# The z gate of the mixers: sigmoid from exp and ln on ScalarE in place of an add and a reciprocal on VectorE

## What was changed

The sigmoid becomes exp(-ln(1 + exp(-z))). VectorE holds exp(-z) down to at most 1e18 with one `tensor_scalar` in place of the add and the reciprocal. ScalarE then takes ln with a bias of one (after its copy of the turned keys), and exp with scale -1 (after the copies of the step before's outputs, ahead of the softmax). VectorE's multiply with `ps_z` moves behind the four operations that give the softmax its maximum.

```diff
+EXP_MOST = 1.0e18
...
+            pool.memset(one[:], 1.0).then_inc(one_ready, 1)
...
                     act.activation(k_t[:, j], ps_a[:, 2 * P:3 * P], ACT.Copy).then_inc(q_ready, 1)
+                    if opening:
+                        act.wait_ge(one_ready, 1)
+                    act.wait_ge(z_min_done, n + 1)
+                    act.activation(silu[:], silu[:], ACT.Ln, bias=one[:]).then_inc(z_ln_done, 1)
                     if c % 2 == 1 and not (last and c == NT - 1):
...
                         outputs(g if c else g - 1, (c - 1) % NT, first and c <= 2)
+                    act.wait_ge(z_ln_done, n + 1)
+                    act.activation(silu[:], silu[:], ACT.Exp, scale=-1.0).then_inc(z_sig_done, 1)
                     act.wait_ge(max_ready, n + 1)
...
                     dve.wait_ge(z_exp_done, n + 1)
-                    do(dve.tensor_scalar(silu[:], silu[:], 1.0, None, ALU.add))
-                    do(dve.reciprocal(silu[:], silu[:]))
-                    dve.tensor_tensor(silu[:], ps_z[:], silu[:], ALU.mult).then_inc(z_used, 1)
+                    dve.tensor_scalar(silu[:], silu[:], EXP_MOST, None, ALU.min).then_inc(z_min_done, 1)
...
                     dve.tensor_tensor(mx[:, 1], sink, mx[:, 0], ALU.subtract).then_inc(max_ready, 1)
+
+                    dve.wait_ge(z_sig_done, n + 1)
+                    dve.tensor_tensor(silu[:], ps_z[:], silu[:], ALU.mult).then_inc(z_used, 1)
...
-            OWN = 10 * NT + 2 * (NT - 1) + (NT - 2)
+            OWN = 8 * NT + 2 * (NT - 1) + (NT - 2)
```

More of the change, by code:

```diff
@@ L748, in mixers @@
         sinks = s.sb("sinks", [P, AH])
+        one = s.sb("one", [P, 1])
         p_t = s.sb("p_t", [P, REP, 2, P])
@@ L773, in mixers @@
         dve_own, pool_own, act_own = s.sem("dve_own"), s.sem("pool_own"), s.sem("act_own")
+        one_ready, z_min_done, z_ln_done, z_sig_done = (s.sem(n) for n in "one_ready z_min_done z_ln_done z_sig_done".split())
         block = s.block()
```

## The computation

```python
z, xbc, dt_raw, q, k, v, gate_ssd, gate_attn = _split(u @ w_in, IN_SIZES)
...
def gated_group_rms_norm(y, z, w):
    b, s, d = y.shape
    g = (y.astype(jnp.float32) * jax.nn.silu(z.astype(jnp.float32))).reshape(b, s, SSD_N_GROUPS, d // SSD_N_GROUPS)
    g = g * lax.rsqrt(jnp.mean(g * g, axis=-1, keepdims=True) + NORM_EPS)
    return (g.reshape(b, s, d) * w.astype(jnp.float32)).astype(y.dtype)
```

## Baseline

| | before |
|---|---|
| median of the timed runs | 2375.77 us |
| profiled execution, span | 2374.3 us |
| TensorE busy, whole span | 92% |
| VectorE busy, whole span | 53% |
| ScalarE busy, whole span | 32% |
| GpSimd busy, whole span | 20% |
| first to last reciprocal of z (start) | 526.7 to 1171.8 us |
| TensorE / VectorE / ScalarE / GpSimd busy, 700 to 800 us | 97.17 / 89.36 / 40.43 / 60.83 us |
| granted TensorE clock, 700 to 800 us | 1.00 |

### Its profile

One profiled execution on the slowest core, in us unless ns is written; L12 is line 12 of the kernel. 1 busy time (PEld: TensorE's weight loads), 2 busy tenths in 40 slices (PEclk: granted clock), 3 DMA queues, 4 the chain that ended last, 5 costly groups with the idle time before them and its releaser, 6 DMA issues. The chain is left out here.

```text
span 2374.3 us, 29202 instructions
## 1 busy us (share of the span) xinstructions
PE 2184.4 (92%) x10502; PEld 1801.9 (76%) x10502; DVE 1267.4 (53%) x1577; ACT 754.2 (32%) x1393; POOL 466.6 (20%) x486
## 2 busy tenths in 40 slices
PE   5997999959989989989979998969999999979997
PEld 5995788847777767767758886857888888868785
DVE  4225545548989989889833322643433434342522
ACT  5212322224344343443443211422222222243432
POOL 0110000135656546566410000000000000000000
PEclk9998999979999999999979999989999999989999
DMA  5212223343333343333254221421111111133353
GB/s 175 75 45 70 91 88 96 108 160 115 100 119 122 113 118 116 108 116 104 75 202 161 104 80 55 149 73 53 44 53 44 47 50 44 35 107 94 97 155 89
DMA packets 125794, 228.54 MB, mean 96 GB/s; under 512 B 25696, under 2 KB 70880, under 8 KB 125696
## 3 DMA queue, kind: packets, MB, share of 16 engines
q1 hardware_dynamic: 82448, 159.91, 21.8%
q0 software_dynamic: 13040, 46.41, 5.8%
q10 hardware_dynamic: 30208, 20.98, 2.7%
HBM read 174.56 MB, written 52.69 MB: 96 GB/s over the span
## 5 line engine op out<-in xcount | busy, mean ns | idle before, releaser
L180 PE MATMUL fu_ps<-h_hi,fu_w_hi 128*128 128x512 f32 x704 | 278.4, 395 | 10.2 <-DVE fu_w_lo L1690 10.2
L182 PE MATMUL fu_ps<-h_hi,fu_w_lo 128*128 128x512 f32 x704 | 276.7, 393 | 0.0
L181 PE MATMUL fu_ps<-h_lo,fu_w_hi 128*128 128x512 f32 x704 | 273.9, 389 | 0.0
L1696 DVE SCALAR_TENSOR_TENSOR fu_xc<-fu_ps,fu_cw,fu_xc 128x1023 f32<-128x1023 f32 x44 | 56.4, 1283 | 298.0 <-ACT fu_xc L1670 298.0
L180 PE MATMUL cf_ps<-u_hi,cf_w_hi 128*128 128x512 f32 x384 | 154.8, 403 | 13.5 <-DVE cf_w_lo L534 13.5
L542 DVE SCALAR_TENSOR_TENSOR cf_xc<-cf_ps,cf_cw,cf_xc 128x1023 f32<-128x1023 f32 (+2 forms) x72 | 92.3, 1281 | 130.1 <-ACT cf_xc L482 124.5
L180 PEld LDWEIGHTS fu_ps<-h_hi,fu_w_hi 128*128 128x128 f32 x704 | 132.9, 189 | 37.0 <-DVE fu_w_lo L1690 10.6
L1670 ACT ACTIVATE fu_xc<-fu_ps,fu_cw 128x1024 f32<-128x1024 f32 x44 | 53.1, 1208 | 327.1 <-PE fu_ps L182 327.1
L182 PEld LDWEIGHTS fu_ps<-h_hi,fu_w_lo 128*128 128x128 f32 x704 | 132.6, 188 | 31.1
L180 PE MATMUL fd_ps<-fd_s_hi,fd_w_hi 128*128 128x512 f32 x352 | 140.8, 400 | 15.9 <-DVE fd_w_lo L1906 15.9
L181 PEld LDWEIGHTS fu_ps<-h_lo,fu_w_hi 128*128 128x128 f32 x704 | 132.7, 189 | 29.7
(11 more groups left out here) (263 smaller groups left out, 5133.7 us busy)
## 6 DMA issues: line engine op xcount, KB each, us to landing
fu_w_raw<-in_w_up SPq DMA_DIRECT2D x44, 512.0 KB, 3.6
mx_a_row<-acs_s SPq DMA_DIRECT2D x32, 512.0 KB, 3.9
cf_w_raw<-in_w_xbc SPq DMA_DIRECT2D x24, 512.0 KB, 3.7
tok_s<-cf_xt POOLq DMA_DIRECT2D x24, 512.0 KB, 3.9
fd_w_raw<-in_w_down SPq DMA_DIRECT2D x32, 384.0 KB, 3.1
fd_w_raw<-in_w_down SPq DMA_DIRECT2D x32, 320.0 KB, 2.9
mx_z_raw<-in_w_z SPq DMA_DIRECT2D x16, 512.0 KB, 4.7
mx_x_in<-tok_s SPq DMA_DIRECT2D x32, 256.0 KB, 3.9
```

What stands on the lines that cost most here:

```text
L180: pe.matmul(dst, s_hi, m_hi, start=first, stop=False)
L181: pe.matmul(dst, s_hi, m_lo, start=False, stop=False)
L182: return pe.matmul(dst, s_lo, m_hi, start=False, stop=last)
L1696: dve.scalar_tensor_tensor(xc[:, j, 1:SEQ], ps[:, j, 0:SEQ - 1], cw[:, bass.ds(i, 1), j, 1], xc[:, j, 1:SEQ], ALU.mult, ALU.add).then_inc( ...
```

## Timing with the edit

Slower: a run takes 0.73% more time than it did.

The changed kernel takes 2392.97 us (median of 4 runs, 2387.72 to 2396.88) against 2375.74 us before (4 runs, 2371.26 to 2377.5): 17 us slower, ratio 1.0073 with a 95% interval of 1.0054 to 1.0092. The profiled execution has a span of 2386.2 us against 2374.3.

The account below looks back on a forecast made before the run. TensorE is nearly always busy but tied to a slightly longer softmax loop through VectorE and ScalarE. Plus 11 us for the multiply and minus 4 us at group ends gave plus 7 us: 2383 us, range 2366 to 2394.

Parts of the forecast that it names:

- the reciprocal stood in idle time: Ahead of the scores, where VectorE waited 10.7 us in all: most of the 107.3 us removed becomes longer VectorE waits.
- the multiply would lengthen the loop by its own size, less something: The 691 ns multiply moves behind the maximum, into the loop: 0.4 us a step in 28 steps, plus 11 us.
- in every second step a part would be given back, with GpSimd's contention falling either way: Where VectorE reached the scores late, part returns; GpSimd starts 1 to 2 us earlier, shifting contention either way; no separate size.
- the ends of the groups would give about 4 us back: At three group ends VectorE's next weight splits come earlier, but z waits for the multiply: 1 to 2 us each, minus 4.

## Afterwards

### Why the prediction was right, and where it was not

The forecast was 2383 us, with a range of 2366 to 2394, and slower by over 0.3% as the likeliest of three outcomes (0.43). The measured 2392.97 us is 0.7% slower and lies in the range, near its end: plus 17 us where plus 7 was forecast. That the number lies in the range is in part luck. The forecast summed a multiply that costs 11 us and ends of groups that give 4 us back. The measured sum has larger terms on both sides that it did not have.

**The main cause.** The kernel is slower because the change does two things to the loop in which TensorE waits for the attention's probabilities, and their cost is larger than what the missing reciprocal gives back. It puts the 0.68 us multiply by z behind the softmax's maximum. And it lets GpSimd start its product of the decay matrix with the masked product (a 128x128 tile that VectorE makes) 1.4 us earlier in the steps in which VectorE also computes the low part of the next gate weights, what is left of them after ScalarE's rounding. With the multiply put back ahead of the attention scores, and the same work otherwise, the kernel took 2374.2 us. With GpSimd's product held back until the low part was done instead (and ScalarE's ln moved behind its split of the weights, which by itself gave 2395.1 us), it took 2370.0 us; with both, 2362.5 us. The kernel before took 2374 to 2376 us. So the change without either cost would be a gain of 12.7 us; the multiply alone takes 7.5 us of that, the early product alone 12 us, and the two together 11 us more than their sum, a surplus known to about 8 us. Taking away either of the two is enough to bring the kernel back to the time before. The gain of 12.7 us includes what the later masked product is worth, which was not tried on the kernel before.

**That the reciprocal stood in idle time** held for the steps in the middle of a group. In the changed kernel VectorE idles 84.4 us for the matmul ahead of its masked product. With only the reciprocal left out, and 107 us of work with it, the kernel before took 2371.0 us against 2374.1. That small gain is a balance: GpSimd's product starts early there too, while the first step and the ends of the groups come out shorter.

**That the multiply would lengthen the loop by its own size, less something,** held for what it costs alone: 7.5 us by the difference between 2370.0 and 2362.5 us, where 0.4 us in 28 steps was 11 us.

**That in every second step a part would be given back, with GpSimd's contention falling either way,** is the step that failed. VectorE had reached the scores late in those steps, and the forecast let the missing reciprocal cure it. The opposite happened: in the steps with chunk 3 or 5 the mask, VectorE's first work on the attention scores, began 1.40 us after them in place of 0.34 us, because the low part of the gate weights, 1.21 us long, now had to wait for ScalarE's rounded weights, found GpSimd's product already running and took 1.98 us. These steps went from 20.18 to 22.10 us: 8 steps, 15.4 us. The forecast named GpSimd's earlier start, but gave its contention no price; it costs 12 us with the multiply ahead of the scores and 23 us with the multiply behind the maximum. Two meetings could have been read from the trace before. GpSimd's product waited for the masked product, and VectorE's low part stood right behind that. And VectorE's decayed state (the scan's state times its decay) would be later where GpSimd's next decay matrix would come up to it: it went from 0.67 to 2.31 us. Exchanging it with its neighbour gave 7 us back (2386.2 us); part of its wait was not new, since before the change the same decay matrix had met the gating product (2.27 us).

**That the ends of the groups would give about 4 us back** held: the three steps with chunk 7 at the ends of groups lost 0.66, 2.33 and 2.30 us, 5.3 together, and TensorE's waits of 20.6 us for the softmax gave way to 13.1 us for the multiply. Not foreseen was the very first step, which ended at 537.09 us in place of 542.09: there the reciprocal did stand in the way, and leaving out it alone brought 538.38 us. By the profiled executions: first step minus 5.0, steps with chunk 3 or 5 plus 15.4, with chunk 2, 4 or 6 plus 7.4, with chunk 1 plus 1.8, ends of groups minus 5.3, the rest about 0; together plus 14.

**TensorE's clock** was no term of the forecast, and the profile shows it in the loss. The steps with chunk 2, 4 or 6 went from 20.30 to 20.91 us, though their loop, from the end of the scores to the end of the copy of the probabilities, grew only from 12.42 to 12.52 us. Five steps of the changed kernel, two of them not of that kind, had a granted clock of 0.85, 0.92, 0.85, 0.93 and 0.92 of 2.4 GHz, where the kernel before had 1.00 in four and 0.92 in the third. They are 2.7, 1.5, 1.7, 3.3 and 1.5 us longer, while the other steps with chunk 2, 4 or 6 changed by 0.2 us on average. Over all steps TensorE stood at 1.2 GHz for 41.0 us in place of 24.8. An estimate from that: half of the 16 us, some 8 us of the 14, passed in this way. Four of the falls came shortly after TensorE had waited 1.0 to 2.0 us for the copy of the probabilities, the wait that grew with the change. But the same wait, 1.6 to 2.0 us long, stands in five other places without a fall behind it, and whether these waits are what makes the clock fall was not tried. In the kernel with neither cost the time at 1.2 GHz was 21.6 us.

### What to carry to other kernels

Before work is taken off an engine, ask what its next instruction releases: here a faster VectorE let GpSimd go first, and the two then stood in each other's way at a place that counted. Whether taken work is worth anything is read from what the engine waits for behind it; where VectorE waited for the matmuls anyway, the reciprocal was free. When a sum has a term of contention "either way", list the pairs that would overlap after the shift and price them: here one such term cost 12 to 23 us, and the whole sum came to 7. With ScalarE doing the sigmoid ahead of the scores and GpSimd's release held back, this kernel did gain 0.5%.

### What the runs showed of the hardware

A VectorE operation with two operands in SBUF and a GpSimd operation with operands in SBUF did not share time but took turns, and the one that came second carried the whole wait in its own duration. The low part of the gate weights took 1.21 to 1.23 us alone, 1.98 us when it began 1.48 us after GpSimd's 2.38 us product, and 2.59 us when it began 0.87 us after it: in both it ended about 1.1 us after GpSimd did. The decayed state, 0.67 us alone, took 1.97 to 2.37 us in nine steps of the changed kernel, and in all nine it ended 0.54 to 0.55 us after GpSimd's decay matrix. The other way round, the GpSimd product took 3.24 us when it began 0.22 us after the low part. An operation of VectorE that reads PSUM for one operand kept its length beside GpSimd: the scaled output took 673 to 681 ns in all of its 28 instances, 27 of which overlapped a GpSimd operation in part or in whole. The Trainium skill says this on its page "SBUF — State Buffer", section "SBUF: two separate sides": the port pair that the two engines share is an exclusive lock, held for the whole instruction by whichever starts first, and a VectorE operation with two SBUF inputs takes it against a GpSimd operation that reads SBUF. The durations above agree with it.
